# A reordered entry to the expert loop of a hybrid decoder step, with unread TensorE products in two waits

## The chip, the cores and the metric

The kernel runs on one NeuronCore of a Trainium2 chip. The metric is the device time of one execution in microseconds (us), the median of several runs. The chip's records of one more, profiled execution say where the time goes. Engines are named as in the profile: PE (TensorE; PEld are its weight loads), DVE (VectorE), ACT (ScalarE), POOL (GpSimd) and SP (SyncE, which issues most transfers).

## The reference, cut to what matters

One layer of a decoder, for a prompt of 256 tokens and 8 samples of 8 tokens, 320 rows of 1024 in all. A mixer part (attention, retention, gated MLP) comes first and is not touched by the change. The second half is a mixture of experts: each token picks 4 of 32 experts by its router logits, and the experts' outputs are added by their gates.

```python
h2 = rmsnorm(x, ln_ffn_g) * (1.0 + sc2) + sh2
...
logits = (x @ router_w) + router_b
top_v, top_i = lax.top_k(logits, TOP_K)
gates = jax.nn.softmax(top_v, axis=-1)
...
hdn = xblk @ w1[e] + b1[e]
g, up = hdn[:, :D_FF], hdn[:, D_FF:]
g = jnp.minimum(g, SWIGLU_LIMIT)
up = jnp.clip(up, -SWIGLU_LIMIT, SWIGLU_LIMIT)
act = (up + 1.0) * (g * jax.nn.sigmoid(g * SWIGLU_ALPHA))
return act @ w2[e] + b2[e]
...
x = x + g2 * f
```

An expert has 1024 x 2048 and 1024 x 1024 weights in fp32, 12.6 MB; all 32 are read.

## The kernel before

**Two stages.** Up to about 540 us the kernel runs the dense part: projections (L1598, L1601), attention, retention, the output projection and the router (L1927). From about 560 us on it loops over the experts in blocks of 64 token slots (`BLOCK`). Every expert has at least one block; an expert with more tokens has more.

**The ring.** Weights come through a ring of 8 slots of 2 MB in SBUF. An expert has 6 units (`EXPERT_UNITS`), four of w1 and two of w2. SP issues one transfer per unit (L512), waiting first on `unit_used`: unit u of the loop goes into the slot that TensorE releases with unit u. Before the loop SP loads expert 0 whole, and of expert 1 the first unit and, in two halves of 1 MB, the second (`load_half`, L485). The second half lies where the tile `T` is, so its load waits until POOL is done with `T` (`h_split` 3).

**The table.** The order of the experts and the number of blocks of each are data. VectorE works them out in some thirty small operations (L1418 to L1454) and signals `diag_ready`; a product with ones on TensorE (L2028) spreads the table over the partitions; VectorE casts it to integers into `table_i` (L1461 to L1467) and signals `table_ready`. All engines wait for that and read their loop bounds from `table_i` with a load of a value (a TENSOR_LOAD in the trace). SP reads two values per expert, the number of blocks so far (`blocks_before`, L499) and the expert (`expert_at`, L502). TensorE reads the total number of blocks (L2037) and two values per expert (L2089, L2090).

**The entry.** Beside the table three other things are made ready:

- The normalised rows `T` are cut into three bf16 parts for the exact gather: ScalarE makes the high part (L899), POOL subtracts it (L700, `h_rest`), ScalarE makes the middle part (L905, for the samples also L907), POOL subtracts that (L708, `h_split`). Each is done for three tiles in the order 2, 0, 1 (`SPLIT_ORDER`), and the L708 stand behind all L700. The gather of the second block waits for `h_split` 3.
- The first block's rows are gathered (L1966), copied out (L934), turned on TensorE (`turn(1)`, four products of L1560) and copied into `xgT` (ScalarE, L938). ScalarE does L938 ahead of its middle parts.
- SP loads the samples' gate rows (`load_rows`, eight transfers of L450), which wait for `h_split` 1 because they go into `T`'s third tile. ScalarE needs them (L955) before its own loop.

SP's order at the entry is: gate rows behind `h_split` 1, second half behind `h_split` 3, table, loop. TensorE's order is: gather, slots (L2023), table product behind `diag_ready`, turn, table, loop. `table_rows`, the operand of the table product, lay in the memory of `xgT`.

In the loop (`expert_block`) TensorE multiplies the block's turned rows with the four units of w1 (L2052, bank 0 and bank 1), adds biases (L2059), gathers the next block (L1978), turns, multiplies with the two units of w2 (L2079) and scatters the block before (L1994, L1999) into output banks that VectorE adds up.

Of the kernel before, what the change touches and what calls it, by code (L numbers as in the profile page):

```python
# [36 lines left out]
NEXP, TOPK = 32, 4  # L37
# [49 lines left out]
ORDER_AT = MAX_BLOCKS + 2 + NEXP  # L87
# [59 lines left out]
def build(nc, ctx, ins, outs):  # L147
# [30 lines left out]
    table_i = sb("table_i", [1, ORDER_AT + NEXP], I32)  # L178
# [109 lines left out]
    table_rows = cut(1536, 4, MAX_BLOCKS)  # L288
# [90 lines left out]
    def used(name):  # L379
        return aux_used[AUX_AT[name] % AUX_BANKS]  # L380
# [27 lines left out]
    def _(sp):  # L408
# [85 lines left out]
        sp.wait_ge(h_split, 3)  # L494
        load_half(1)
        sp.wait_ge(table_ready, 1)

        def blocks_before(e):
            return sp.value_load(table_i[0:1, bass.ds(MAX_BLOCKS + 1 + e, 1)], min_val=1, max_val=MAX_BLOCKS)  # L499
# [4 lines left out]
        with sp.Fori(0, NEXP // 4 - 1) as g:  # L504
            for u in range(4 * EXPERT_UNITS):
                if u % EXPERT_UNITS == 0:
                    blocks = blocks_before(4 * g + (u // EXPERT_UNITS + 1))
                e, j = divmod(u + SLOTS, EXPERT_UNITS)
                if j == 0 or u == 0:
                    expert = expert_at(4 * g + e)  # L510
                sp.wait_ge(unit_used, EXPERT_UNITS * blocks + u % EXPERT_UNITS)
                sp.dma_start(ring[:, u % SLOTS, :], ins["w_moe"][bass.ds(expert, 1), j, :, :].rearrange("a p n -> p (a n)")).then_inc(unit_in[u % SLOTS], 16)  # L512
        for u in range(4 * EXPERT_UNITS - SLOTS):
# [23 lines left out]
    def _(pool):  # L537
# [157 lines left out]
        def h_rest_of(t):  # L695

            r = ROWS[t]
            pool.wait_ge(h_high, 3)
            pool.wait_ge(gathered, 1)
            nc.gpsimd.tensor_tensor(T[0:r, t, :], T[0:r, t, :], h_parts[t][0][0:r], ALU.subtract).then_inc(h_rest, 1)  # L700
# [21 lines left out]
    def _(act):  # L722
# [235 lines left out]
        n_blocks = act.value_load(table_i[0:1, MAX_BLOCKS:MAX_BLOCKS + 1], min_val=NEXP, max_val=MAX_BLOCKS - 1)  # L958
# [22 lines left out]
    def _(dve):  # L981
# [479 lines left out]
        done(X.tensor_scalar(slot_base, table[:, 1, :], float(BLOCK), None, ALU.mult))  # L1461
        done(X.tensor_copy(table_i[0:1, 0:MAX_BLOCKS], table[0:1, 0, :]))
        done(X.tensor_copy(table_i[0:1, ORDER_AT:ORDER_AT + NEXP], table[0:1, 2, 0:NEXP]))
        X.tensor_copy(table_i[0:1, MAX_BLOCKS + 1:MAX_BLOCKS + 1 + NEXP], table[0:1, 3, 0:NEXP]).then_inc(used("table"), 1)
        aux_taken(dve, "table")
        done(X.tensor_copy(table_i[0:1, MAX_BLOCKS:MAX_BLOCKS + 1], cum_of[0:1, NEXP - 1:NEXP]))
        done(X.tensor_copy(table_i[0:1, MAX_BLOCKS + 1 + NEXP:ORDER_AT], cum_of[0:1, NEXP - 1:NEXP]), table_ready)  # L1467
# [25 lines left out]
        n_blocks = dve.value_load(table_i[0:1, MAX_BLOCKS:MAX_BLOCKS + 1], min_val=NEXP, max_val=MAX_BLOCKS - 1)  # L1493
# [62 lines left out]
    def _(pe):  # L1556
# [461 lines left out]

        gather_first()
# [5 lines left out]
        last.then_inc(aux_ready, 1)  # L2025
        pe.wait_ge(diag_ready, 1)
# [3 lines left out]
        turn(1)  # L2030
# [6 lines left out]
        n_blocks = pe.value_load(table_i[0:1, MAX_BLOCKS:MAX_BLOCKS + 1], min_val=NEXP, max_val=MAX_BLOCKS - 1)  # L2037
# [49 lines left out]
        with pe.Fori(0, NEXP // 4) as g:  # L2087
            for c in range(4):
                before = pe.value_load(table_i[0:1, bass.ds(4 * g + (MAX_BLOCKS + 1 + c), 1)], min_val=0, max_val=MAX_BLOCKS - 1)  # L2089
                through = pe.value_load(table_i[0:1, bass.ds(4 * g + (MAX_BLOCKS + 2 + c), 1)], min_val=1, max_val=MAX_BLOCKS - 1)  # L2090
                with pe.Fori(before + 1, through + 1) as i:
                    expert_block(i, g, c)
        pe.wait_ge(pick_widened, 1)
# [131 lines left out]
```

## Time and profile before

| | |
|---|---|
| median of 3 runs | 1496.12 us (1495.77 to 1498.29) |
| the profiled execution, its time | 1500.92 us |
| the profiled execution, its span (first to last instruction) | 1498.8 us |
| mean granted TensorE clock | 0.985 |
| PE busy | 1440.3 us (96%) |
| DVE, ACT, POOL busy | 639.7, 374.4, 135.5 us |
| read from HBM | 490.44 MB |

Times in rows are microseconds from the span's start. A busy PE is not a PE at its peak: matmuls are pipelined, and their ends are modelled. A written fp32 product stands as two instructions in the trace (L1598 has 336 products and 672 instructions). Of the DMA queue of SP the trace has the issue of each transfer; SPq marks these. The brackets at the end of a row give the idle time ahead of the instruction on its engine and what ended it.

### The profile page before, as it was taken

To read this page: it belongs to the slowest core of one execution; us is meant where nothing else is said; L and a number is where in the kernel's file an instruction comes from. 1 tells how busy PE (TensorE), PEld (TensorE's weight loads), DVE (VectorE), ACT (ScalarE), POOL (GpSimd) and SP (SyncE) were. 2 spreads that over 40 slices of the span, in tenths; PEclk is the share of its full clock that TensorE was granted. 3 is DMA by queue.
4 is the path that set the end of the run, shared out by engine and by line. 5 is a ranking of instruction groups with operands and counts; after the bars stand their busy time and mean duration, and the time that the engine had idled before them with its cause. 6 is when DMAs were issued, how large, how long until landed. Compare 5 with 4: busy or idle time off the path is not lost.

```text
span 1498.8 us, 21628 instructions
## 1 busy us (share of the span) xinstructions
PE 1440.3 (96%) x8358; PEld 611.8 (41%) x8359; DVE 639.7 (43%) x1052; ACT 374.4 (25%) x618; POOL 135.5 (9%) x127
## 2 busy tenths in 40 slices
PE   5999999999999969999999999999999999999998
PEld 3455565555554543333333333333333333333332
DVE  1241223664268484443443433434435334344354
ACT  2133332312242243121221221221212212212121
POOL 0000000315149420000000000000000000000000
PEclk9999999999999969999999999999999999999999
DMA  9873533353243959999999989999999999999995
GB/s 376 303 290 115 197 122 132 104 182 127 73 153 118 340 231 379 429 427 428 429 429 428 428 374 429 427 428 429 430 427 428 429 385 428 429 427 429 429 429 233
DMA packets 40957, 495.78 MB, mean 331 GB/s; under 512 B 5492, under 2 KB 6292, under 8 KB 11988
## 3 DMA queue, kind: packets, MB, share of 16 engines
q1 hardware_dynamic: 36052, 480.21, 77.5%
q0 software_dynamic: 4864, 14.98, 3.6%
q8 instruction: 30, 0.49, 0.1%
q14 instruction: 11, 0.09, 0.0%
HBM read 490.44 MB, written 4.73 MB: 330 GB/s over the span
## 4 chain that ended last, share of the span: by engine, by line
PE 87%; DMA 6%; DVE 4%; ACT 1%; issue 1%; SPq 0%; POOL 0%; DVEq 0%; POOLq 0%; ACTq 0%
PE ps L2052 29%; PE ps L1598 17%; PE ps L2079 15%; PE ps L1601 5%; DMA memory<-in_w_moe 5%; PE ps L1978 4%; PE ps L1560 4%; PE ps L1994 3%; PE ps L1576 2%; DMA memory<-in_w_dense 1%; PE ps L1999 1%; PE ps L2059 1%; DMA arena<-in_cache_v 1%; PE ps L1710 1%; PE ps L1737 1%
## 5 line engine op out<-in xcount | busy, mean ns | idle before, releaser
L2052 PE MATMUL ps<-memory,arena 128*64 128x512 f32 x2176 | 483.8, 597 | 9.7 <-DMA memory<-in_w_moe 5.8
L1598 PE MATMUL ps<-memory,xT 128*128 128x512 f32 x672 | 297.3, 597 | 1.8 <-ACT xT L785 1.5
L2052 PEld LDWEIGHTS ps<-memory,arena 128*64 128x64 f32 x2176 | 153.4, 137 | 309.3 <-issue 292.5
L2079 PE MATMUL ps<-memory,arena 128*64 128x512 f32 x1088 | 248.5, 598 | 0.1
L1598 PEld LDWEIGHTS ps<-memory,xT 128*128 128x128 f32 x672 | 124.7, 190 | 150.3 <-issue 146.9
L2079 PEld LDWEIGHTS ps<-memory,arena 128*64 128x64 f32 x1088 | 72.4, 136 | 138.2 <-issue 127.5
L1515 DVE TENSOR_SCALAR arena<-ps 128x512 f32<-128x512 f32 x34 | 23.5, 691 | 243.4 <-PE ps L2059 243.4
L934 ACT ACTIVATE xT<-ps 128x512 f32<-128x512 f32 x35 | 20.9, 599 | 317.1 <-PE ps L1978 313.4
L1523 DVE SCALAR_TENSOR_TENSOR xT<-ps,arena,mod 128x1024 f32<-128x1024 f32 x68 | 87.0, 1279 | 8.7 <-PE ps L1994 8.7
L1526 DVE TENSOR_TENSOR R<-R,xT 128x1024 f32<-128x1024 f32 x68 | 83.3, 1225 | 2.4
L1601 PE MATMUL ps<-memory,xT 128*64 128x256 f32 x672 | 80.9, 396 | 0.0
L1513 DVE TENSOR_SCALAR arena<-ps 128x512 f32<-128x512 f32 x34 | 23.5, 691 | 109.1 <-PE ps L2059 109.1
L1978 PE MATMUL ps<-W,arena 128*64 128x512 bf16 (+1 forms) x408 | 65.9, 387 | 0.0
L1601 PEld LDWEIGHTS ps<-memory,xT 128*64 128x64 f32 x672 | 48.1, 142 | 31.6 <-issue 9.8
L938 ACT ACTIVATE arena<-ps 128x512 f32<-128x512 f32 x35 | 20.9, 597 | 156.9 <-PE ps L1560 156.9
L966 ACT ACTIVATE arena<-arena 128x512 f32<-128x512 f32 x34 | 21.4, 629 | 150.2 <-DVE arena L1513 150.2
L1529 DVE SCALAR_TENSOR_TENSOR xT<-ps,arena,memory 128x512 f32<-128x512 f32 x34 | 25.5, 750 | 71.9 <-PE ps L1999 71.9
L1994 PE MATMUL ps<-xT,arena 64*128 64x512 bf16 x408 | 55.9, 380 | 0.0
L1503 DVE TENSOR_TENSOR xT<-ps,xT 128x512 f32<-128x512 f32 x34 | 23.5, 691 | 63.4 <-ACT xT L962 63.4
L761 ACT ACTIVATE memory<-ps 128x512 f32<-128x512 f32 (+1 forms) x52 | 24.9, 484 | 77.4 <-PE ps L1598 57.8
L962 ACT ACT_TABLE_LOAD x34 | 43.6, 1283 | 0.9 <-issue 0.3
L966 ACT ACT_TABLE_LOAD x34 | 43.6, 1283 | 0.6
(338 smaller groups left out, 1245.5 us busy)
## 6 DMA issues: line engine op xcount, KB each, us to landing
memory<-in_w_moe SPq DMA_DIRECT2D x191, 2048.0 KB, 20.7
memory<-in_w_dense SPq DMA_DIRECT2D x33, 2048.0 KB, 9.3
memory<-in_state POOLq DMA_DIRECT2D x8, 256.0 KB, 6.8
out_sample_retention<-memory POOLq DMA_DIRECT2D x8, 256.0 KB, 5.2
memory<-mod_rows SPq DMA_DIRECT2D x4, 512.0 KB, 8.7
memory<-in_w_moe SPq DMA_DIRECT2D x2, 1024.0 KB, 11.3
arena<-in_b POOLq DMA_DIRECT2D x9, 128.0 KB, 3.6
R<-in_x_prompt SPq DMA_DIRECT2D x1, 1024.0 KB, 10.2
```

What stands on the lines that cost most here:

```text
L962: A(y_parts[:, 0, :], ps[:, 2, :], ACT.Copy).then_inc(y_high, 1)
L966: A(g_act, g_cut, ACT.Gelu_apprx_sigmoid).then_inc(g_act_ready, 1)
L1523: X.scalar_tensor_tensor(out=halves(grown), in0=ps[:, 6:8, :], scalar=gate_last[:, t:t + 1], in1=halves(gate2[t]), op0=ALU.mult, op1=ALU.m ...
L1526: X.tensor_tensor(R[:, t, :], R[:, t, :], grown, ALU.add).then_inc(summed, 1)
L1560: return nc.tensor.transpose(out, in_, ident[0:r, 0:r], **kw)
L1576: last = mm(aux_bank(name)[32 * j:32 * j + 32, 0:128], silu_c[:, k, :], wv[:, k, 128 * j:128 * j + 128], start=(k == 0), stop=(k == KD - 1 ...
L1598: last = mm(banks[t][0], xT[:, k, t * P:t * P + P], wv[:, k, :], start=(k == 0), stop=(k == KD - 1), skip_group_check=True)
L1601: last = mm(banks[2 + a][0], xT[:, k, 2 * P:TOKENS], wv[:, k, 256 * a:256 * a + 256], start=(k == 0), stop=(k == KD - 1), skip_group_check ...
L1978: last = mm(ps[64 * a:64 * a + 64, 3, :], pick[0:rows, t, :], part[0:rows, HALF * a:HALF * a + HALF], start=(t == 0 and m == 0), stop=(t = ...
L1994: last = mm(ps[:, first + a, :], pickT[64 * a:64 * a + 64, t * P:(t + 1) * P], y_parts[64 * a:64 * a + 64, n, :], start=(n == 0), stop=(n ...
L2052: last = mm(ps[64 * a:64 * a + 64, half, :], xgT[:, k, j % 2, :], wv[:, k, HALF * a:HALF * a + HALF], start=(j % 2 == 0 and k == 0), stop= ...
L2079: last = mm(ps[64 * a:64 * a + 64, 2, :], actT[:, k, j - 4, :], wv[:, k, HALF * a:HALF * a + HALF], start=False, stop=(j == 5 and k == 3), ...
```

## The change

It touches the entry to the loop on five engines:

- **VectorE** casts the whole table with one copy of 256 values, then the total, and signals `table_ready`; the row base (`slot_base`) follows. The table's places in `table_i` move accordingly (`FIRST_AT`, `TOTAL_AT`).
- **POOL** waits for `diag_ready` too before each L700.
- **TensorE** does `turn(1)` ahead of the table product, for which `table_rows` moves to memory of its own. `keep_running` issues products whose results are never read: three in the wait for `diag_ready`, six in that for the table. The total is read behind the loop.
- **SP** issues the second half not ahead of the table but behind the loop's first unit. For this the first of the loop's groups (four experts) is written out ahead of the loop.

```diff
+ORDER_AT, FIRST_AT = 2 * MAX_BLOCKS, 3 * MAX_BLOCKS
+TOTAL_AT = FIRST_AT + NEXP
...
-    table_i = sb("table_i", [1, ORDER_AT + NEXP], I32)
+    table_i = sb("table_i", [1, 4 * MAX_BLOCKS], I32)
...
-    table_rows = cut(1536, 4, MAX_BLOCKS)
+    table_rows = cut(5056, 4, MAX_BLOCKS)
...
         load_rows(gate2[2][0:64], 10, gate2_in)
-        sp.wait_ge(h_split, 3)
-        load_half(1)
         sp.wait_ge(table_ready, 1)
...
-        with sp.Fori(0, NEXP // 4 - 1) as g:
+        def load_group(g):
+
             for u in range(4 * EXPERT_UNITS):
...
                 sp.dma_start(ring[:, u % SLOTS, :], ins["w_moe"][bass.ds(expert, 1), j, :, :].rearrange("a p n -> p (a n)")).then_inc(unit_in[u % SLOTS], 16)
+                if isinstance(g, int) and u == 0:
+                    sp.wait_ge(h_split, 3)
+                    load_half(1)
+
+        load_group(0)
+        with sp.Fori(1, NEXP // 4 - 1) as g:
+            load_group(g)
...
             pool.wait_ge(gathered, 1)
+            pool.wait_ge(diag_ready, 1)
             nc.gpsimd.tensor_tensor(T[0:r, t, :], T[0:r, t, :], h_parts[t][0][0:r], ALU.subtract).then_inc(h_rest, 1)
...
-        done(X.tensor_scalar(slot_base, table[:, 1, :], float(BLOCK), None, ALU.mult))
-        done(X.tensor_copy(table_i[0:1, 0:MAX_BLOCKS], table[0:1, 0, :]))
-        done(X.tensor_copy(table_i[0:1, ORDER_AT:ORDER_AT + NEXP], table[0:1, 2, 0:NEXP]))
-        X.tensor_copy(table_i[0:1, MAX_BLOCKS + 1:MAX_BLOCKS + 1 + NEXP], table[0:1, 3, 0:NEXP]).then_inc(used("table"), 1)
+        done(X.tensor_copy(table_i[0:1, :], aux_bank("table")[0:1, 0:4 * MAX_BLOCKS]))
+        done(X.tensor_copy(table_i[0:1, TOTAL_AT:TOTAL_AT + 1], cum_of[0:1, NEXP - 1:NEXP]), table_ready)
+        X.tensor_scalar(slot_base, table[:, 1, :], float(BLOCK), None, ALU.mult).then_inc(used("table"), 1)
         aux_taken(dve, "table")
-        done(X.tensor_copy(table_i[0:1, MAX_BLOCKS:MAX_BLOCKS + 1], cum_of[0:1, NEXP - 1:NEXP]))
-        done(X.tensor_copy(table_i[0:1, MAX_BLOCKS + 1 + NEXP:ORDER_AT], cum_of[0:1, NEXP - 1:NEXP]), table_ready)
...
+        def keep_running(n):
+
+            for _ in range(n):
+                mm(ps[:, 0, 0:3 * BLOCK], ones, pick_first.rearrange("p t s -> p (t s)"), start=True, stop=True)
+
...
         last.then_inc(aux_ready, 1)
+        turn(1)
+        keep_running(3)
         pe.wait_ge(diag_ready, 1)
...
            start=True, stop=True).then_inc(aux_ready, 1)
-        turn(1)
+        keep_running(6)
...
         pe.wait_ge(table_ready, 1)
-        n_blocks = pe.value_load(table_i[0:1, MAX_BLOCKS:MAX_BLOCKS + 1], min_val=NEXP, max_val=MAX_BLOCKS - 1)
```

On TensorE, from the gather of the first rows to the first read inside the loop, the order before was as follows (`ps<-consts,xT` with `xg_rows` is the turn, L2028 the table product, `aux_used0` to `aux_used2` stand for VectorE being done with the small tables):

```order
L2023 MATMUL ps<-consts,arena 32x64 x2
L2028 MATMUL ps<-arena,consts 128x256 [waits aux_used0,diag_ready]
L1560 MATMUL ps<-consts,xT 128x128 [waits xg_rows]
L1560 MATMUL ps<-consts,xT 128x128 x3
L2037 TENSOR_LOAD table_i [waits b1_split,aux_used0,y_clean,aux_used2,aux_used1,table_ready]
L2037 ISA x2
L2087 UNCONDITIONAL_BRANCH
L2087 ISA
L2089 TENSOR_LOAD table_i
```

It now is:

```order
L2033 MATMUL ps<-consts,arena 32x64 x2
L1565 MATMUL ps<-consts,xT 128x128 [waits xg_rows]
L1565 MATMUL ps<-consts,xT 128x128 x3
L2027 MATMUL ps<-arena,consts 128x192 x3
L2040 MATMUL ps<-arena,consts 128x256 [waits aux_used0,diag_ready]
L2027 MATMUL ps<-arena,consts 128x192 x6
L2098 UNCONDITIONAL_BRANCH [waits b1_split,aux_used0,y_clean,aux_used2,aux_used1,table_ready]
L2098 ISA
L2100 TENSOR_LOAD table_i
```

The turn went ahead of the table product, products of L2027 stand on both sides of that, and one load of a value is gone from ahead of the loop.

On SP, from the gate rows to the first unit of the loop and what follows it, the order before was:

```order
L450 DMA memory<-mod_rows 8x1024 [waits h_split]
L450 DMA memory<-mod_rows 8x1024 x7
L485 DMA memory<-in_w_moe 128x2048 [waits h_split]
L504 UNCONDITIONAL_BRANCH [waits table_ready]
L504 ISA
L499 TENSOR_LOAD table_i
L499 ISA x2
L502 ISA
L502 TENSOR_LOAD table_i
L502 ISA x2
L511 REGISTER_ALU
L512 ISA [waits unit_used]
```

It now is:

```order
L451 DMA memory<-mod_rows 8x1024 [waits h_split]
L451 DMA memory<-mod_rows 8x1024 x7
L498 TENSOR_LOAD table_i [waits table_ready]
L498 ISA x2
L501 TENSOR_LOAD table_i
L501 ISA x2
L511 REGISTER_ALU
L512 ISA [waits unit_used]
L512 DMA memory<-in_w_moe 128x4096
L486 DMA memory<-in_w_moe 128x2048 [waits h_split]
```

The half (L485, now L486) and its wait went from ahead of the table to behind the first unit, and the branch into the loop is gone from here.

On VectorE, from the last row of the table to the slots, the order before was (L1414 picks the second block's slots):

```order
L1454 SCALAR_TENSOR_TENSOR arena<-consts,arena 128x64 [waits dve_step]
L1455 SCALAR_TENSOR_TENSOR arena<-consts,arena 128x32 [waits diag_ready]
L1414 TENSOR_TENSOR arena<-consts,arena 128x192 [waits dve_step]
L1461 TENSOR_SCALAR arena<-ps 128x64 [waits aux_ready]
L1462 CAST table_i<-ps 1x64 [waits dve_step]
L1463 CAST table_i<-ps 1x32 [waits dve_step]
L1464 CAST table_i<-ps 1x32 [waits dve_step]
L1466 CAST table_i<-arena 1x1 [waits aux_used0]
L1467 CAST table_i<-arena 1x1 [waits dve_step]
L1470 TENSOR_TENSOR arena<-ps,arena 32x320 [waits slots_turned,table_ready]
```

It now is:

```order
L1462 SCALAR_TENSOR_TENSOR arena<-consts,arena 128x64 [waits dve_step]
L1463 SCALAR_TENSOR_TENSOR arena<-consts,arena 128x32 [waits diag_ready]
L1422 TENSOR_TENSOR arena<-consts,arena 128x192 [waits dve_step]
L1469 CAST table_i<-ps 1x256 [waits aux_ready]
L1470 CAST table_i<-arena 1x1 [waits dve_step]
L1471 TENSOR_SCALAR arena<-ps 128x64 [waits table_ready]
L1475 TENSOR_TENSOR arena<-ps,arena 32x320 [waits slots_turned,aux_used0]
```

Four casts became one, one cast of a single value is gone, and the row base went behind `table_ready`. Line numbers in the prediction are those of the kernel before.

## Rows read from the trace of the kernel before

**Rows 1.** The chain that ended last, 610 to 1500: start, us, what.
```profile
840.56 34.91 DMA memory<-in_w_moe
...
1169.74 32.78 DMA memory<-in_w_moe
```

**Rows 2.** TensorE's waits in 835 to 880: total us, times, longest.
```profile
PE ps L2052 <- DMA memory<-in_w_moe: 3.8, 4, 1.2
```

**Rows 3.** Windows: us, busy PE, PEld, DVE, ACT, POOL, then clock, DMA share, GB/s.
```profile
600.00:700.00 100.00, 99.99 (x569) 34.97 (x567) 43.03 (x66) 22.84 (x30) 0.00 (x0) 1.00 1.01 428
...
890.00:900.00 10.00, 10.00 (x49) 3.27 (x47) 3.49 (x9) 2.78 (x4) 0.00 (x0) 1.00 0.59 226
```

**Rows 4.** Timeline of SP's queue, 560 to 568: start, us, what is issued.
```profile
560.71 2.65 SPq L450 DMA_DIRECT2D memory<-mod_rows  x8
564.88 0.36 SPq L485 DMA_DIRECT2D memory<-in_w_moe  x1
567.23 0.38 SPq L512 DMA_DIRECT2D memory<-in_w_moe  x1
```

**Rows 5.** Timeline of POOL, 545 to 561.
```profile
545.75 6.32 POOL L700 TENSOR_TENSOR memory<-memory,W 64x1024 f32<-64x1024 f32 x3 [3.73 <-PE ps L1966]
558.57 2.12 POOL L708 TENSOR_TENSOR W<-memory,W 64x1024 bf16<-64x1024 f32 x1 [6.50 <-ACT W L907]
```

**Rows 6.** Timeline of ScalarE, 555 to 556.
```profile
555.81 0.60 ACT L938 ACTIVATE arena<-ps 128x512 f32<-128x512 f32 x1 [8.95 <-PE ps L1560]
```

**Rows 7.** Timeline of VectorE, the table's rows, 545 to 554.
```profile
545.88 2.10 DVE L1448 TENSOR_TENSOR arena<-arena 128x1 f32<-128x1 f32 x1
...
548.01 2.08 DVE L1449 TENSOR_SCALAR arena<-consts,arena 128x64 f32<-128x64 f32 x1
...
550.12 2.02 DVE L1450 SCALAR_TENSOR_TENSOR arena<-consts,arena 128x64 f32<-128x64 f32 x1
...
553.17 0.28 DVE L1454 SCALAR_TENSOR_TENSOR arena<-consts,arena 128x64 f32<-128x64 f32 x1
```

**Rows 8.** Instructions on `table_i`: count, ns min/median/max, first and last start.
```profile
L499 SPq TENSOR_LOAD <-table_i x31: 262/273/490, 565.5 to 1436.1; - x31
...
L2037 PEldq TENSOR_LOAD <-table_i x1: 490/490/490, 556.8 to 556.8; - x1
...
L2089 PEldq TENSOR_LOAD <-table_i x32: 297/302/318, 557.9 to 1459.2; - x32
```

**Rows 9.** Timeline of VectorE, the table's casts and the slots, 555 to 557.
```profile
555.02 0.21 DVE L1462 CAST table_i<-ps 1x64 int32<-1x64 f32 x1
...
555.87 0.14 DVE L1467 CAST table_i<-arena 1x1 int32<-1x1 f32 x1
...
556.05 0.48 DVE L1470 TENSOR_TENSOR arena<-ps,arena 32x320 bf16<-32x320 f32 x1
```

**Rows 10.** Timeline of VectorE, three operations beside POOL elsewhere.
```profile
418.28 5.36 DVE L1218 TENSOR_SCALAR stat<-stat 128x8 f32<-128x8 f32 x1
...
454.14 0.69 DVE L1273 TENSOR_TENSOR memory<-ps,memory 128x512 f32<-128x512 f32 x1
...
561.44 3.43 DVE L1480 COPY arena<-arena 128x3 f32<-128x3 f32 x1 [2.36 <-ACT arena L953]
```

**Rows 11.** TensorE: chain (511.80, 570.02), timeline, and the window 555 to 560.
```profile
511.80 7.06 PE ps L1598 x16
...
545.51 0.86 PE L2023 MATMUL ps<-consts,arena 128*32 128x128 f32 x12
...
553.51 1.21 PE L2028 MATMUL ps<-arena,consts 32*128 32x256 f32 x2 [7.13 <-DVE arena L1454]
...
554.65 1.11 PE L1560 MATMUL ps<-consts,xT 128*128 128x128 f32 x4
...
559.66 9.91 PE L2052 MATMUL ps<-memory,arena 128*64 128x512 f32 x32 [3.89 <-issue]
...
570.02 7.02 PE ps L2052 x32
...
555.00:560.00 5.00, 1.11 (x6) 0.67 (x6) 3.23 (x11) 4.14 (x5) 1.44 (x1) 0.50 0.00 2
```

More of the change, by code:

```diff
@@ L84 @@
 MAX_BLOCKS = 64
-ORDER_AT = MAX_BLOCKS + 2 + NEXP
+ORDER_AT, FIRST_AT = 2 * MAX_BLOCKS, 3 * MAX_BLOCKS
+TOTAL_AT = FIRST_AT + NEXP
 OFF_GRID = 0.4717
@@ L493, in _ @@
         load_rows(gate2[2][0:64], 10, gate2_in)
-        sp.wait_ge(h_split, 3)
-        load_half(1)
         sp.wait_ge(table_ready, 1)
         def blocks_before(e):
-            return sp.value_load(table_i[0:1, bass.ds(MAX_BLOCKS + 1 + e, 1)], min_val=1, max_val=MAX_BLOCKS)
+            return sp.value_load(table_i[0:1, bass.ds(FIRST_AT + e, 1)], min_val=1, max_val=MAX_BLOCKS)
         def expert_at(place):
             return sp.value_load(table_i[0:1, bass.ds(ORDER_AT + place, 1)], min_val=0, max_val=NEXP - 1)
-        with sp.Fori(0, NEXP // 4 - 1) as g:
+        def load_group(g):
             for u in range(4 * EXPERT_UNITS):
@@ L957, in _ @@
         act.wait_ge(table_ready, 1)
-        n_blocks = act.value_load(table_i[0:1, MAX_BLOCKS:MAX_BLOCKS + 1], min_val=NEXP, max_val=MAX_BLOCKS - 1)
+        n_blocks = act.value_load(table_i[0:1, TOTAL_AT:TOTAL_AT + 1], min_val=NEXP, max_val=MAX_BLOCKS - 1)
         act.wait_ge(y_clean, 1)
@@ L1492, in _ @@
         dve.wait_ge(table_ready, 1)
-        n_blocks = dve.value_load(table_i[0:1, MAX_BLOCKS:MAX_BLOCKS + 1], min_val=NEXP, max_val=MAX_BLOCKS - 1)
+        n_blocks = dve.value_load(table_i[0:1, TOTAL_AT:TOTAL_AT + 1], min_val=NEXP, max_val=MAX_BLOCKS - 1)
         dve.wait_ge(sample_spread, 2)
@@ L2088, in _ @@
             for c in range(4):
-                before = pe.value_load(table_i[0:1, bass.ds(4 * g + (MAX_BLOCKS + 1 + c), 1)], min_val=0, max_val=MAX_BLOCKS - 1)
-                through = pe.value_load(table_i[0:1, bass.ds(4 * g + (MAX_BLOCKS + 2 + c), 1)], min_val=1, max_val=MAX_BLOCKS - 1)
+                before = pe.value_load(table_i[0:1, bass.ds(4 * g + (FIRST_AT + c), 1)], min_val=0, max_val=MAX_BLOCKS - 1)
+                through = pe.value_load(table_i[0:1, bass.ds(4 * g + (FIRST_AT + 1 + c), 1)], min_val=1, max_val=MAX_BLOCKS - 1)
                 with pe.Fori(before + 1, through + 1) as i:
                     expert_block(i, g, c)
+        n_blocks = pe.value_load(table_i[0:1, TOTAL_AT:TOTAL_AT + 1], min_val=NEXP, max_val=MAX_BLOCKS - 1)
         pe.wait_ge(pick_widened, 1)
```

## The prediction, made before the changed kernel had run

> **What bounds the kernel now.** I read the chain that ended last first, then TensorE's waits and windows of the expert loop, then the stretch 540 to 570 engine by engine. In the loop the chain is TensorE, except for two pieces that are transfers of expert weights: one issued at 840.56 that lands 34.9 us later, and one at 1169.74 [rows 1]. Ahead of the first landing, at 875.5, TensorE waits four times for weights, 3.8 us together [rows 2]. The transfers meanwhile run without a break at 428 GB/s; only after that landing does the stream fall, to 226 GB/s in 890 to 900 [rows 3]: the eight slots are full and SP waits for TensorE to release one. So until 875 the stream of weights sets the pace, with TensorE 3.8 us ahead of it, and what comes after hangs on that landing: the later releases, the second landing at 1202.5 and the last blocks keep their distance from it. **What moves the end is when the stream starts**, not when TensorE enters the loop, as long as TensorE loses no more than 3.8 us against the stream.
>
> The stream starts with the half unit that SP issues at 564.88; the first unit of the loop follows at 567.23 [rows 4]. SP reaches the half by waiting for POOL: eight row loads at 560.71 wait for the first of the three L708, the half for the last. POOL's three L708 wait for ScalarE's parts (L905, L907), and ScalarE stood behind its copy L938, which waits for the turn on TensorE [rows 5, 6]; that turn stands behind the table product, and this waits for VectorE's diag_ready. VectorE is late there because POOL runs its three L700 at the same time: L1448 to L1450 take 2.10, 2.08 and 2.02 us, each ending just after one L700, where their like without POOL takes 0.28 (L1454) [rows 5, 7].
>
> **The change, part by part.** *POOL's subtractions wait for diag_ready.* L1449 and L1450 fall to 0.28; L1448 is narrower and I give it 0.2 (0.28 at most). Of 6.20 us 0.76 stay: diag_ready comes 5.4 us earlier, at 553.45 - 5.4 = 548.0. The memset ahead of them is not moved. POOL then starts its three L700 at about 548.1, not at 545.75: 2.3 us later, ending at 548.1 + 6.32 = 554.4.
>
> *The turn ahead of the table product.* ScalarE's copy L938 waits for it, so it goes from 555.81 to about 547.5: L2023 ends at 546.4 and a turn takes 1.11 [rows 11]. The parts L905 and L907 then follow each L700 by 1 to 2 us, and POOL finds its first L708 ready when the last L700 ends. Its idle 6.50 us [rows 5] is gone: first L708 from 554.4 to 556.5, where it ended at 560.69, so 4.2 us earlier. The other two end at 558.6 and 560.7. Next in line is POOL itself, six subtractions without a break.
>
> *SP.* It wakes at 556.5 for the eight row loads, 2.65 us [rows 4]: done at 559.15. It no longer waits for the third L708 ahead of the table. From the end of the half's issue (565.24) to the first unit it took 1.99 us, of which 0.25 was loop entry ahead of the first read of the table, at 565.5 [rows 4, 8]. The first group stands in line now, so I take 1.74 (1.99 at most): first unit at 560.9. The half follows when the third L708 ends, at 560.7, so at about 561.3, inside the first unit's 2 MB, which take 4.9 us at 428 GB/s. The same bytes now stream from 560.9, in another order, and not from 564.88: **4.0 us earlier**. The half is not added to the stream, for it headed it before too.
>
> *The table in one copy.* Two operations stand ahead of table_ready in place of six. A copy of 64 took 0.21 and one of 1 element 0.14 (L1467) [rows 9]; by these, 256 take about 0.4. But POOL now works beside them. The scan and the pick after diag_ready read two operands in SBUF, as L1448 did, so the pick ends after the first L700, at 550.3. A copy from PSUM is not held: L1273 takes 0.69 with POOL at work [rows 10]. The one-element copy reads SBUF and no row shows one beside POOL: from 0.14 to the end of the second L700 (552.3). I take the latter, the nearest rows being L1448 to L1450. Table ready at 552.4 (550.9 if free), against 556.02; after it the row base (0.2) and L1470 (0.48): 553.1 (551.7). SP wants the table only at 559.15.
>
> *TensorE's loads and products.* Its first matmul came 3.1 us after L1470 [rows 9, 11]. The load of the block count is moved behind the loop; from its start to the next load's was 1.1 us, of which 0.2 stays, as the first read of the table takes 0.49 and a later one 0.30 [rows 8]. So 2.2 us, and entry at 555.3 (553.9). At the end that load lies beside the last block's products. The unread products: 16 instructions of L1598 make 8 products of 512 columns in 7.06 us [rows 11], so one of 192 columns takes 0.33 and nine 3.0 us at 2.4 GHz, twice that at 1.2. Three lie in the wait for diag_ready, six in the wait for the table; at 1.2 GHz turn, products and table (1.21) in a row would end at about 554.6 and hold entry to 556.8. Nothing but the first block waits for that.
>
> What they may give: the first block's first 32 instructions took 9.91 us where the next 32 took 7.02, 2.9 us, at a granted clock of 0.50 (1.2 GHz) [rows 11]. If the clock held, TensorE would be 2.9 us further ahead of a stream that it already waits for, so I count nothing. The Trainium skill ("TensorE: Matmul & The Clock Gate", the section on HAM oscillation) says that gaps drop the clock and that a kernel should avoid them. By it alone the sum would hold those 2.9 us too; the waits for weights speak against it, and the rival "TensorE paces" has that result.
>
> **Sum:** nothing from clock, copies and loads, 4.0 from the stream. The profiled execution took 1500.92 (span 1498.8), so 1496.9; the median of the runs is 4.8 lower, so 1496.12 - 4.0 = **1492.1**.
>
> **Rivals.** *A, the forecast,* 3.3 to 4.6 us: chance 0.66.
>
> *B, TensorE's first release takes over from SP.* The first unit needs its slot released, 16 instructions into the block. At 2.4 GHz they take 3.5 us (half of 7.02), at 1.2 about 7. With entry at 555.3 and the lower clock all through: 562.3; with the products late, 556.8 + 7 = 563.8. Then the stream starts 1.1 to 2.6 us early: 1493.5 to 1495.0. For it: the clock was 0.50 there, and TensorE still idles 2 to 5 us ahead of entry. Against: the gap was longer before. Chance 0.15.
>
> *C, TensorE paces after all:* entry 4.4 to 5.8 us early and up to 2.9 of clock, 8.7 in all: 1487.4 to 1491.7. Against: the four waits, and 428 GB/s before and after each. Chance 0.08.
>
> *D, slower: POOL starves VectorE.* POOL now has six subtractions in a row. L1480, a copy of 3 elements, took 3.43 us through two L708, and L1218 5.36 us for 8 elements with POOL at work [rows 10]. If the pick is held so until 560.7, it ends at 561.1, the table at 561.7, L1470 at 562.5, entry at 564.7, and the first release at 571.1 (6.4 later as before, 9.91 less 3.5): the stream starts 6.2 us late, 1502.3. It decides from a table ready later than about 555.6: entry 558.5, release at 564.9, no gain. Against: the same three L700 let one operation of VectorE through after each. The Trainium skill ("SBUF — State Buffer", the section Who interferes with whom) has the rule behind it: VectorE operations with two SBUF inputs contend with GpSimd operations that read SBUF, and the loser blocks for the whole instruction. The trace agrees (2.10 us for one element); it speaks against moving six of them beside the table. Chance 0.06.
>
> *E, the stream's start is not worth its distance:* a hole later in the first group, for SP now issues 24 units from straight code, or transfers slowed beside other work. One like that of 890 to 900 (226 of 428 GB/s, so 4.7 us) would take it all: 1496.8. No row speaks for it. Chance 0.05.
>
> **Chances and range.** A measurement of this kernel tells about 0.2%, 3.0 us, from no change. Faster by more: nearly all of A, all of C, little of B, 0.74. Within: B's rest, A's low edge, most of E, 0.19. Slower: D and a part of E, 0.07. The range reaches from half of C, 1489.5, over A to B's end and a little of E, 1495.2. A alone: 1491.5 to 1492.8, and a us of spread between runs either side.
>
> **What would show it.** Right: L1448 to L1450 together under 0.9 us; the first L708 ending near 556.5; SP's row loads there, its first loop unit near 560.9 and the half behind it; a landing near 871.5 with TensorE waiting for it, longer than 3.8 us in all; the rest shifted alike. Wrong: an unshifted first landing, or none that TensorE waits for (C); a first unit right after TensorE's 16th instruction (B); a pick over 4 us (D); under 428 GB/s between 575 and 870 (E). That the unread products are needed for the gain would also be wrong, unless the first unit is seen waiting for TensorE.

## The result, and the profile after

The changed kernel takes 1502.09 us (median of 20 runs, 1497.80 to 1505.16) where the kernel before takes 1496.62 (20 runs). The ratio is 1.0029, 95% interval 1.0018 to 1.0040: **slower by 4.3 us (2.7 to 6.0)**. (The medians lie 5.5 apart, inside that interval; sizes below go by the ratio.) The forecast was 1492.1, faster by 4.0, with a range of 1489.5 to 1495.2. It was wrong in sign, and the measurement lies outside the range.

One warning on reading the two profiles. The executions differ by some us in the dense layers ahead of the change, which it leaves alone: TensorE's first product of the first gather starts at 538.42 in the changed kernel and at 540.55 in this execution of the kernel before.

```profile
540.55 1.12 PE L1966 MATMUL ps<-memory,arena 128*64 128x512 f32 x2 [1.38 <-DVE arena L1422]
```

So everything below is told as a distance from that product, the gather. From the gather to the end of the span the kernel before takes 1498.8 - 540.55 = 958.3 us and the changed one 1499.5 - 538.42 = 961.1: 2.8 more, although its span is only 0.7 longer.

The timeline of the changed kernel, 538 to 567 (start, us, engine and line; POOL is GpSimd; L708 and L716 are its subtractions, L700 and L708 before; L1422 is the pick, L1469 to L1475 the casts of the table, the row base and the slots, L2063 the expert products):

```profile
538.42 5.25 PE L1971 MATMUL ps<-memory,arena 128*64 128x512 f32 x12 [1.39 <-DVE arena L1430]
...
543.95 0.26 DVE L1457 TENSOR_SCALAR arena<-consts,arena 128x64 f32<-128x64 f32 x1
544.24 0.28 DVE L1458 SCALAR_TENSOR_TENSOR arena<-consts,arena 128x64 f32<-128x64 f32 x1
...
545.55 0.29 DVE L1462 SCALAR_TENSOR_TENSOR arena<-consts,arena 128x64 f32<-128x64 f32 x1
...
546.01 6.28 POOL L708 TENSOR_TENSOR memory<-memory,W 64x1024 f32<-64x1024 f32 x3 [6.12 <-DVE arena L1462]
546.13 10.53 DVE L1422 TENSOR_TENSOR arena<-consts,arena 128x192 bf16<-128x192 f32 x1
...
552.25 2.12 POOL L716 TENSOR_TENSOR W<-memory,W 64x1024 bf16<-64x1024 f32 x1
...
554.33 2.12 POOL L716 TENSOR_TENSOR mod<-memory,W 128x1024 bf16<-128x1024 f32 x1
554.39 2.65 SPq L451 DMA_DIRECT2D memory<-mod_rows  x8
...
556.40 2.23 POOL L716 TENSOR_TENSOR low<-memory,W 128x1024 bf16<-128x1024 f32 x1
...
556.58 0.41 DVE L1469 CAST table_i<-ps 1x256 int32<-1x256 f32 x1
...
557.02 0.14 DVE L1470 CAST table_i<-arena 1x1 int32<-1x1 f32 x1
...
557.46 0.48 DVE L1475 TENSOR_TENSOR arena<-ps,arena 32x320 bf16<-32x320 f32 x1
...
560.39 8.71 PE L2063 MATMUL ps<-memory,arena 128*64 128x512 f32 x32 [11.59 <-issue]
...
565.87 0.38 SPq L512 DMA_DIRECT2D memory<-in_w_moe  x1
...
566.31 0.42 SPq L486 DMA_DIRECT2D memory<-in_w_moe  x1
```

Read it against [rows 4, 5, 7]. The placement is quick now: L1457 and L1458 take 0.26 and 0.28 where their like took 2.08 and 2.02. GpSimd's six subtractions stand without a break from 546.01 to 558.63. And VectorE's pick, 0.36 us of work when nothing disturbs it, begins 0.12 us after the first of them and ends at 556.66, behind the fifth. The table is ready at 557.16, 18.7 us after the gather; in the kernel before it was ready at 15.5 (556.01 by [rows 9]). SP has sent its gate rows by 557.04 and could go on; instead it sends the first unit at 565.87, once TensorE, which enters at 560.39, has released a slot, and the half right behind it. Before, the half headed the stream 24.3 us after the gather; now the stream starts at 27.4. That is 3.1 us late.

The same in windows of the changed kernel (columns as in [rows 3]): no expert weights move from 550 to 565; the 54 GB/s in between are the gate rows.

```profile
550.00:555.00 5.00, 0.00 (x0) 0.00 (x0) 5.00 (x1) 3.15 (x5) 5.00 (x4) 0.85 0.00 0
555.00:560.00 5.00, 0.00 (x0) 0.00 (x0) 4.60 (x10) 0.00 (x0) 3.63 (x2) 0.50 0.18 54
560.00:565.00 5.00, 4.61 (x14) 1.44 (x16) 1.59 (x5) 3.90 (x6) 0.00 (x0) 0.63 0.01 3
565.00:570.00 5.00, 5.00 (x27) 1.57 (x25) 1.45 (x6) 0.64 (x1) 0.00 (x0) 1.00 0.64 203
```

From there on nothing is new. From 575 to 870 the transfers move 428 GB/s, as in [rows 3], so rival E of the prediction, a slower stream, is not what happened. The chain of the changed kernel has the landing and the late transfer of [rows 1] again:

```profile
841.02 35.11 DMA memory<-in_w_moe
...
1170.36 32.88 DMA memory<-in_w_moe
```

The first lands at 876.13, 310.3 us after the stream started at 565.87 and 623.4 before the end of the span. In the kernel before these two are 875.47 - 564.88 = 310.6 and 1498.8 - 875.47 = 623.3. The distances hold; only the start moved.

### The profile page after: what moved, and what is told of

The parts are those of the page before. It is cut to its first block, busy times and chain, and to the rows that moved or that the text cites. A ratio compares the mean times of both kernels' runs of the same rounds, so it can differ in the third digit from the quotient of the medians.

```text
span 1499.5 us, 21650 instructions
## 1 busy us (share of the span) xinstructions
PE 1442.8 (96%) x8376; PEld 614.2 (41%) x8377; DVE 641.8 (43%) x1049; ACT 374.6 (25%) x618; POOL 134.5 (9%) x127
## 4 chain that ended last, share of the span: by engine, by line
PE 86%; DMA 8%; DVE 4%; ACT 1%; issue 1%; SPq 0%; POOL 0%; DVEq 0%; POOLq 0%; ACTq 0%
PE ps L2063 28%; PE ps L1603 18%; PE ps L2090 15%; DMA memory<-in_w_moe 7%; PE ps L1606 5%; PE ps L1983 4%; PE ps L1565 4%; PE ps L1999 3%; PE ps L1581 2%; DMA memory<-in_w_dense 1%; PE ps L2004 1%; PE ps L2070 1%; PE ps L1715 1%; PE ps L1742 1%; DVE arena L1422 1%
## 5 line engine op out<-in xcount | busy, mean ns | idle before, releaser
L2063 PE MATMUL ps<-memory,arena 128*64 128x512 f32 x2176 | 482.9, 596 | 18.3 <-issue 11.6
L2063 PEld LDWEIGHTS ps<-memory,arena 128*64 128x64 f32 x2176 | 152.9, 137 | 317.4 <-issue 299.2
L942 ACT ACTIVATE xT<-ps 128x512 f32<-128x512 f32 x35 | 20.9, 598 | 319.8 <-PE ps L1983 315.9
L974 ACT ACTIVATE arena<-arena 128x512 f32<-128x512 f32 x34 | 21.4, 629 | 153.5 <-DVE arena L1518 153.5
L946 ACT ACTIVATE arena<-ps 128x512 f32<-128x512 f32 x35 | 20.9, 597 | 148.1 <-PE ps L1565 147.9
L1581 PE MATMUL ps<-memory 128*32 128x128 f32 x768 | 29.0, 316 | 16.5 <-DMA memory<-in_w_dense 15.1
```

The lines of the kernel that those rows point to most:

```text
L1581: last = mm(aux_bank(name)[32 * j:32 * j + 32, 0:128], silu_c[:, k, :], wv[:, k, 128 * j:128 * j + 128], start=(k == 0), stop=(k == KD - 1 ...
L2063: last = mm(ps[64 * a:64 * a + 64, half, :], xgT[:, k, j % 2, :], wv[:, k, HALF * a:HALF * a + HALF], start=(j % 2 == 0 and k == 0), stop= ...
```

## The experiments

The theory after the result: one operation of VectorE, the pick, is held by GpSimd's unbroken run of six, the table waits behind it, TensorE behind the table, SP's first unit behind TensorE. The rivals: GpSimd's new wait as such, the unread products and the clock, or the new order on SP. Each run compares with runs of the kernel before on the same chip. The table gives, from each profile, the distance from the gather (us) of: the table ready, TensorE's first expert product, SP's half, SP's first unit, and the end of the span; then the ratio of the times. Each distance comes from one execution. A second profile of the kernel before (e14) and one of e2 (e15) end at 958.5 and 962.1, against 958.3 and 961.4 in the table, so a difference of under 0.7 us at the end says nothing.

| kernel | table | TensorE | half | unit | end | ratio (95%) |
|---|---|---|---|---|---|---|
| before | 15.5 | 19.1 | 24.3 | 26.7 | 958.3 | 1 |
| changed | 18.7 | 22.0 | 27.9 | 27.4 | 961.1 | 1.0029 (1.0018 to 1.0040) |
| e1 pick behind the table | 8.9 | 21.4 | 27.4 | 27.0 | 960.2 | 1.0020 (1.0007 to 1.0034) |
| e2 no wait on GpSimd | 21.3 | 24.7 | 29.1 | 28.6 | 961.4 | 1.0032 (1.0014 to 1.0049) |
| e3 no products | 18.7 | 22.0 | 27.7 | 27.3 | 960.5 | 1.0024 (1.0013 to 1.0035) |
| e4 half put back | 18.8 | 22.1 | 20.2 | 29.0 | 959.9 | 1.0007 (0.9994 to 1.0021) |
| e5 pick behind the slots | 8.9 | 12.1 | 20.9 | 20.4 | 953.6 | 0.9971 (0.9958 to 0.9985) |
| e6 pick early | 8.9 | 12.1 | 20.9 | 20.4 | 953.9 | 0.9965 (0.9952 to 0.9978) |
| e7 GpSimd's wait alone | 19.4 | 23.0 | 20.2 | 28.4 | 958.9 | 1.0008 (0.9993 to 1.0022) |
| e8 e6, unit ahead of rows | 8.9 | 12.1 | 20.2 | 16.0 | 951.8 | 0.9961 (0.9944 to 0.9979) |
| e9 e6, no products | 9.8 | 13.1 | 20.8 | 20.4 | 953.5 | 0.9961 (0.9948 to 0.9975) |
| e10 e8, no products | 9.8 | 13.1 | 21.7 | 18.3 | 957.7 | 0.9968 (0.9955 to 0.9982) |
| e11 wait for the table | 8.8 | 12.0 | 22.2 | 21.8 | 955.1 | 0.9982 (0.9966 to 0.9999) |
| e12 e6, half put back | 8.9 | 12.1 | 20.2 | 22.2 | 954.9 | 0.9967 (0.9954 to 0.9981) |
| e13 a gap on GpSimd | 10.4 | 13.7 | 21.6 | 21.2 | 954.6 | 0.9964 (0.9946 to 0.9981) |

**e1, the pick moved behind the casts of the table.**

```diff
-        pick_slots()
         aux_filled(dve, "table")
...
         aux_taken(dve, "table")
+        pick_slots()
         dve.wait_ge(slots_turned, 1)
```

> The changed kernel with the one-hot pick of VectorE moved behind the casts of the table. Theory (the pick is held through five subtractions of GpSimd, 10.5 us, and the table waits behind it): the table is ready by 548.5 to 552 instead of 557.2, SP is then the last one, the first unit of the loop goes out some 5 to 7 us ahead of the changed kernel's (20.5 us behind the end of the gather instead of 27.5), and the kernel takes 1491 to 1494 us, 2.5 to 5.5 under the kernel before. Rival 1 (the unread products or the new order on SP cost the time): the table comes early all the same, but the time stays at 1500 to 1503. Rival 2 (the end does not follow the start of the stream): first unit early, time unchanged within 1.5 us.

The table came as early as expected, and nothing was won by it, so the first experiment missed. Its timeline says why:

```profile
551.02 9.10 DVE L1422 TENSOR_TENSOR arena<-consts,arena 128x192 bf16<-128x192 f32 x1
...
560.15 0.48 DVE L1474 TENSOR_TENSOR arena<-ps,arena 32x320 bf16<-32x320 f32 x1
...
563.24 8.80 PE L2062 MATMUL ps<-memory,arena 128*64 128x512 f32 x32 [11.06 <-issue]
```

The hold only moved by one place. TensorE's wait ahead of the loop is for the slots too (`for name in ("lg2", "pos", "slots", "table"): aux_taken(pe, name)`), and the subtraction on the slots, L1474, now stood behind the pick: it ended at 560.63, and TensorE entered 2.6 us later (2.5 in the changed kernel, 560.39 against 557.94).

**e2, GpSimd's wait for diag_ready taken out; e7, that wait alone added to the kernel before.**

```diff
-            pool.wait_ge(diag_ready, 1)
```

> The changed kernel without GpSimd's wait for diag_ready. Theory: the three first subtractions fall on the four last operations of the placement again, as before, so diag_ready comes 4 to 5.5 us later than in the changed kernel, and the pick then still meets the other three; the table is no earlier than in the changed kernel by more than 2 us, and the time is 1497 to 1503 us. Rival (the added wait itself makes the loss): the time goes back to the kernel before's or under it, 1492 to 1497.

> The kernel before with nothing but GpSimd's wait for diag_ready added. Theory (the wait turns two runs of three subtractions into six back to back, and the pick meets them all): the pick starts 7.7 us behind the gather and ends at 18, the table is ready at 20 instead of 15.5, the first unit goes out at 28 to 30 with the half ahead of it at 20.3, which counts as a stream that starts 1.5 to 3 us later than before: 1498.5 to 1500.5 where before takes 1497.4. Rival (the wait is harmless, it is the rest of the change that costs): 1495.5 to 1497.5.

Either part by itself makes the table late. Without the wait (e2) the first subtractions meet the placement again, but the turn now comes early, so the other three follow at once, and a one-element operation of the placement is held through five. That is another operation than expected (the pick comes later and takes 0.36 us), and diag_ready comes 12 us later than in the changed kernel, not 4 to 5.5; only the time is as forecast:

```profile
545.79 6.29 POOL L707 TENSOR_TENSOR memory<-memory,W 64x1024 f32<-64x1024 f32 x3 [3.71 <-PE ps L1970]
...
545.94 10.32 DVE L1455 TENSOR_TENSOR arena<-arena 128x1 f32<-128x1 f32 x1
...
552.04 2.13 POOL L715 TENSOR_TENSOR W<-memory,W 64x1024 bf16<-64x1024 f32 x1
```

With the wait alone (e7) the table product, and the turn behind it, come early as well, and the pick is held as long as in the changed kernel, 10.53 us:

```profile
546.83 10.53 DVE L1415 TENSOR_TENSOR arena<-consts,arena 128x192 bf16<-128x192 f32 x1
```

What both have, and the kernel before has not, is six subtractions in a row: before, GpSimd stood idle for 6.50 us between the third and the fourth [rows 5], and the rest of the table's work went through in that gap. e7's time can't be told from no change: its table is 3.9 us late, but its half goes out ahead of the hole.

**e3, without the unread products.**

```diff
-        keep_running(3)
...
-        keep_running(6)
```

> The changed kernel without the nine unread products. Theory (late table): no change within 1 us against the changed kernel, 1500 to 1503, since TensorE waits for the table for over 7 us after the last of them. Rival (clock): without them TensorE's first 16 products of the loop run at another granted clock, and their release moves by 1 to 4 us, the time with it.

As the theory said: nothing but noise, so the products are no cause of the loss. They don't change the clock much either, as TensorE waits so long after them: in the 5 us from about its entry the granted clock is 0.70 without them (565 to 570) and 0.63 with them (560 to 565).

**e4, the half put back ahead of SP's wait for the table.**

```diff
+        sp.wait_ge(h_split, 3)
+        load_half(1)
         sp.wait_ge(table_ready, 1)
...
-                if isinstance(g, int) and u == 0:
-                    sp.wait_ge(h_split, 3)
-                    load_half(1)
```

> The changed kernel with the load of the second half of unit 1 put back ahead of SP's wait for the table. Theory (late table, and with the half behind the first unit the queue stands empty until then): the half (1024 KB, 2.4 us at 428 GB/s) goes out by 559 and is through before the first unit, so the stream ends 2.0 to 2.6 us earlier than in the changed kernel: 1498.5 to 1500.5. Rival (the order on SP makes the whole loss): the time goes down to the kernel before's 1496.6 or under. Rival (the half's place is worth nothing): within 1 us of the changed kernel.

The time came down by about as much as expected, to a ratio that is unclear against the kernel before. In the profiled execution the end comes 1.2 us earlier, not 2.4. The first unit itself is 1.5 us later: TensorE's first 16 products take 6.8 us, where the changed kernel's take 5.5, at a granted clock of 0.50 in the 5 us from its entry, where the changed kernel has 0.63. From the first unit to the landing it is then 308.0 us (308.2 in the kernel before), where the changed kernel, with the half behind the first unit, has 310.3. So with a late table the new order on SP costs the cover that the half gave. That is likely a part of the loss (the intervals of e4 and the changed kernel just overlap); e4 alone doesn't exclude that it is the whole of it. The experiments below do: e5, e6 and e13 keep the new order and gain, and e12, with the old order and an early table, is no better than e6.

**e5, the pick behind the subtraction on the slots as well; e6, the pick right behind the first block's pick, ahead of the placement.** The edit of e6 (e5 puts the same line behind `aux_taken(dve, "slots")`):

```diff
         X.tensor_tensor(pick_first, iota...is_equal).then_inc(first_picked, 1)
+        pick_slots()
...
-        pick_slots()
         aux_filled(dve, "table")
```

> The changed kernel with the one-hot pick behind VectorE's subtraction on the turned slots as well: e1 left it ahead of that, and TensorE waited there for the slots until 18.8 us behind the start of the gather. Theory (the hold of the pick is passed on through whatever stands behind it and TensorE waits for): table by 9 and slots by 10 us behind the gather, TensorE's first expert product by 13, the first unit of the loop at 20 to 21 (27.5 in the changed kernel, 26.7 before, with half a unit sent at 24.3 there), and the time 1492 to 1495 us where the kernel before takes 1497.4. Rival (the subtraction on the slots, which reads SBUF too, is held by GpSimd itself): slots at 13.9 or later, TensorE's entry at 16 to 21, the first unit at 21 to 27, and the time 1495 to 1500.

> The changed kernel with the one-hot pick right behind that of the first block, ahead of the placement, where GpSimd stands still. Theory: the pick takes 0.4 us, everything up to diag_ready comes 0.4 us later, table by 9.4, first unit at 20 to 21 us behind the gather, and the time 1492 to 1495 us where the kernel before takes 1497.4 (ratio 0.9965 to 0.9985). Rival (order on SP or products cost the time): 1498 to 1502.

Moving one instruction of 0.36 us turns a loss of 4.3 us into a gain of 4.3 (e5) and 5.2 (e6). The timeline and the chain of e6:

```profile
542.24 0.35 DVE L1422 TENSOR_TENSOR arena<-consts,arena 128x192 bf16<-128x192 f32 x1
...
551.09 0.14 DVE L1469 CAST table_i<-arena 1x1 int32<-1x1 f32 x1
...
552.60 7.85 DVE L1480 TENSOR_TENSOR arena<-arena 128x12 f32<-128x12 f32 x1
...
554.49 7.09 PE L2062 MATMUL ps<-memory,arena 128*64 128x512 f32 x32 [1.81 <-issue]
...
562.83 0.38 SPq L512 DMA_DIRECT2D memory<-in_w_moe  x1
...
837.90 35.07 DMA memory<-in_w_moe
```

GpSimd still holds an operation, L1480 for 7.85 us, but TensorE's entry and SP's first unit don't wait for that one. (Work behind it reaches TensorE later: there it costs 0.35 us of idle time, at 573.) The landing, at 872.97, is 310.1 us behind the first unit and 623.3 ahead of the end of the span (1496.3), as in both kernels above.

**e13, a gap made on purpose:** GpSimd waits for the pick behind its first subtraction.

```diff
             pool.wait_ge(diag_ready, 1)
+            if t != SPLIT_ORDER[0]:
+                pool.wait_ge(picked, 1)
```

> The changed kernel with GpSimd waiting for the pick behind its first subtraction, so that it stands still there until the pick is through. Theory (the held operation goes as soon as GpSimd leaves a gap): the pick ends 9.8 to 10.2 us behind the gather, about 2.4 us after it began, the table is ready by 10.8, GpSimd's six end at 20.6 instead of 20.2, the first unit goes out at 20.7 to 21.2, and the ratio to before is 0.997 to 0.999. Rival (it is the pick's own length beside other SBUF work, not GpSimd's unbroken run): the pick takes 4 us or more all the same, and the time stays over the kernel before's.

```profile
545.91 2.12 POOL L710 TENSOR_TENSOR memory<-memory,W 64x1024 f32<-64x1024 f32 x1 [6.11 <-DVE arena L1464]
546.03 2.21 DVE L1424 TENSOR_TENSOR arena<-consts,arena 128x192 bf16<-128x192 f32 x1
...
548.42 4.21 POOL L710 TENSOR_TENSOR memory<-memory,W 128x1024 f32<-128x1024 f32 x2 [0.39 <-DVE arena L1424]
```

Same place, same operation, same first subtraction: 2.21 us instead of 10.53, for 0.39 us of GpSimd's time. So the length is not the pick's own; it is that of GpSimd's work without a gap. And as e5, e6 and e13 keep every other part of the change (the early turn, the table in one copy, the products, SP's order with the first group written out) and gain, none of these makes the loss by itself.

**e11, GpSimd waits for the table instead of diag_ready.**

```diff
-            pool.wait_ge(diag_ready, 1)
+            pool.wait_ge(table_ready, 1)
```

> The changed kernel with GpSimd waiting for table_ready instead of diag_ready; the pick stays where it is. Theory (nothing is wrong with the place of the pick so long as GpSimd stands still then): the pick takes 0.4 us, the table is ready 9.3 us behind the gather, GpSimd starts 1.8 us later than in the changed kernel, the gate rows go out at 17.8 and the first unit at 22.2 us, 2.1 us ahead of the kernel before's half: ratio to before 0.9975 to 0.9995. Rival (the six subtractions back to back cost by themselves): 1.000 or more.

The pick stays where the change has it and takes 0.36 us, as GpSimd stands still. The gain is 2.7 us (0.1 to 5.1). In the profiles its first unit and its end come 1.3 and 1.1 us behind e6's, as GpSimd starts 1.4 later (8.9 us behind the gather, not 7.6).

**e12, e6 with the half put back; e9, e6 without the products.**

> e6 with the second half of unit 1 put back ahead of SP's wait for the table, where the kernel before had it. Theory: GpSimd's last subtraction ends at 20.1 us behind the gather and the half goes out at 20.2, the first unit behind the reads of the table at 22.2, while the half takes 2.4 us on the queues; so the stream starts 0.2 us ahead of e6's and is as long: no difference to e6 that can be measured (within 1 us). Rival (the new order on SP brings a part of the gain): over 1.5 us slower than e6.

> e6 without the nine unread products. Theory (SP, which sends its first unit 20.45 us behind the gather, sets the start of the stream): TensorE enters at the same 12.1, its first sixteen products may run at 1.2 GHz and take 6.8 us as in e4 instead of 3.9 as in e8, which ends at 18.9, still ahead of SP: no change within 1 us of e6, ratio to before 0.996 to 0.998. Rival (the products bring the gain by the clock): slower than e6 by 2 us or more.

Both are e6 within their intervals. With an early table neither the order of the half nor the products are worth anything that can be measured. The products do what they say: in e6 the granted clock is 1.00 in 551 to 555, ahead of TensorE's entry, and in e9 0.50 in 546 to 550, at the same distance from the gather. But SP sets the first unit at 20.4 either way.

**e8, e6 with the first unit ahead of the gate rows on SP; e10, e8 without the products.**

```diff
-        sp.wait_ge(h_split, 1)
-        load_rows(gate2[2][0:64], 10, gate2_in)
         sp.wait_ge(table_ready, 1)
...
                 if isinstance(g, int) and u == 0:
+                    sp.wait_ge(h_split, 1)
+                    load_rows(gate2[2][0:64], 10, gate2_in)
                     sp.wait_ge(h_split, 3)
```

> e6 with the eight loads of gate rows moved behind the first unit of the loop on SP, ahead of the second half. Theory (the stream's start sets the end): SP is free to send the first unit when TensorE releases it, 16 to 18.5 us behind the gather instead of 20 to 21, and the time is another 2 to 4 us under e6's: 1489 to 1492. Rival (from here on something else bounds, such as the landing of the half or TensorE's release): within 1 us of e6. Rival (the gate rows now come late for ScalarE ahead of its loop): slower than e6.

> e8 without the nine unread products. In e8 TensorE's release sets the first unit (16.0 us behind the gather). Theory (there the clock counts): if the granted clock is at its lower level at the entry, as it was in e4, the release comes 3 us later, the first unit at 19, and the time is 1 to 3 us over e8's. Rival (the clock is high at the entry without them too): first unit at 16.0 and the time of e8.

In e8 the first unit goes out 4.5 us earlier than in e6, yet the end is only 2.1 earlier in the profiles, and by the times the two can't be told apart. The timeline and a window of e8 show what was given back:

```profile
551.16 0.36 SPq L510 DMA_DIRECT2D memory<-in_w_moe  x1
551.58 2.85 SPq L451 DMA_DIRECT2D memory<-mod_rows  x8
...
561.39 0.63 ACT L963 ACTIVATE memory<-memory 64x512 f32<-64x512 f32 x1 [4.52 <-DMA memory<-mod_rows]
...
560.00:565.00 5.00, 1.87 (x10) 0.41 (x6) 0.69 (x1) 2.55 (x4) 0.00 (x0) 1.00 1.03 425
```

The rows, now issued behind 2 MB of weights, land 7.2 us after the last of them is issued (554.13 to 561.36); ScalarE waits 4.52 us for them ahead of its loop, and TensorE, behind ScalarE and VectorE, is busy for 1.87 of 5 us. The landing then comes 313.2 us behind the first unit, 3.1 more than in e6, and that takes back most of the 4.5. This was the third rival of that run, in part. In e10 the products matter at last, as TensorE releases the first unit there: 18.3 us behind the gather against 16.0. In the times (0.9968 and 0.9961, intervals that overlap) it doesn't show. (The profiled execution of e10, the slowest of its 14, ends 5.9 us behind e8's, more than those 2.3; ScalarE waits 6.88 us for the rows in it.)

**e14 and e15, the kernel before and e2 profiled once more** (one execution each, 1502.73 and 1502.21 us).

> The kernel before, profiled once more. If what lets an operation of VectorE through between two subtractions of GpSimd is fixed by the program, its three operations ahead of diag_ready take 2.1, 2.1 and 2.0 us again. If it is a matter of chance, one of them takes 4.1 or 6.2 us this time.

> e2 profiled once more: there the same one-element operation, at the same place against the same three subtractions, took 10.3 us. Fixed by the program: 10.3 us again. Chance: another of 2.1, 4.2, 6.2, 8.3, 10.3 us.

```profile
547.54 6.27 POOL L700 TENSOR_TENSOR memory<-memory,W 64x1024 f32<-64x1024 f32 x3 [3.72 <-PE ps L1966]
547.68 6.15 DVE L1448 TENSOR_TENSOR arena<-arena 128x1 f32<-128x1 f32 x1
```

This is the kernel before, unchanged, in e14. L1448 was not let through after the first L700, as in [rows 7]; it was held to the end of the third, 6.15 us, and L1449 and L1450 were then free. In e15 an operation was held for 10.36 us, again through five. So the program doesn't fix that an operation slips in between two subtractions. The three together take 6.2 us in the one execution and 6.7 in the other, so that their sum hardly shows the difference.

## Why the prediction was wrong, point by point

- *What bounds the kernel: the start of the stream.* Right. In the changed kernel, e2, e6 and e13 the first unit goes out at 565.87, 569.23, 562.83 and 559.52, and the landing of the chain follows 310.0 to 310.3 us later in each. The loss came through the same term as the gain that was forecast.
- *diag_ready 5.4 us earlier, the turn early, GpSimd's idle gone.* Right to a tenth. diag_ready at 7.4 us behind the gather where it was 12.9; the first L716 ends at 554.37, 15.95 behind the gather, and the forecast's 556.5 was 15.95 behind that of before. SP's row loads start there.
- ***"The pick ends after the first L700, at 550.3."* This step failed.** That is 9.75 us behind the gather; the pick ended at 18.2. I took L1448 to L1450, each let through after one subtraction, for how GpSimd and VectorE share, and set aside the two rows that said otherwise, L1480 through two subtractions and L1218 for 5.36 us [rows 10]. L1218 ended at 423.64, and the run of three GpSimd operations beside it at 423.60: in the same trace an operation had been held to the end of a whole run. e14, with L1448 held to the end of its run, shows that the three were no rule. What the kernel before has is a bound: GpSimd's run ended after three, so the hold was at most 6.3 us however it fell. The change removes that bound in the same stroke with which it removes the idle time of GpSimd that I booked as the gain. GpSimd's rows beside L1218 in the kernel before:

```profile
418.00 3.75 POOL L640 TENSOR_TENSOR memory<-memory,consts 64x1024 f32<-64x1024 f32 x2
421.71 1.89 POOL L607 TENSOR_TENSOR memory<-memory,consts 128x1024 f32<-128x1024 f32 x1
```

- *The one-element copy held to 552.3.* Wrong, and harmless: it takes 0.14 us beside GpSimd in e6, and the subtraction on the slots its 0.48. With the pick out of the way the table is ready 8.9 us behind the gather, not 11.85.
- *"SP wants the table only at 559.15."* True of SP, but TensorE wanted it too: the first unit needs TensorE's release, and that comes 8.7 us behind the table here. This chain stood in rivals B and D and not in the sum.
- *Rival D* had the mechanism and the chain, at a chance of 0.06. That its time (1502.3) comes so near is luck: it held the pick to the sixth subtraction and put the stream 6.2 us late, where it was 3.1. In the trace the pick stayed blocked over four ends of GpSimd's subtractions and went at the fifth, 10.53 us for 0.36 us of work. The Trainium skill ("SBUF — State Buffer", the section Who interferes with whom) says that VectorE with two SBUF inputs contends with GpSimd where that reads SBUF, that the shared port pair is an exclusive lock, and that whoever issues first has it for the whole instruction while the other fully blocks. The trace agrees that it blocks fully, but not for one instruction alone; it is the measured hold that has to be counted.
- *Clock and products counted at nothing.* Right where SP sets the first unit (e9), and in the changed kernel, where TensorE waits for the table long after the products (e3).
- *The sum of 4.0.* With the hold gone it holds: e6 sends its first unit 20.45 us behind the gather, where the forecast's 560.9 was 20.35, and its ratio of 0.9965 (0.9952 to 0.9978) takes in the forecast's 0.9973.

e5, e6, e8, e9, e10, e12 and e13 beat both kernels and can't be told from one another; e6 without the products (e9) is the one with the least in it.

## What to carry to other kernels

Before an engine's idle gap is closed, list what another engine gets done in that gap: what GpSimd gains, VectorE can lose as a hold. Put VectorE work of the kinds that were held here (most of it with two operands in SBUF) ahead of a run of GpSimd's, or behind everything that others wait for, or leave a gap in the run; 0.4 us of gap was enough here. And one trace in which an operation slips through three times is one sample, so bound such a hold by the whole run of the other engine.

## What the runs showed of the hardware that was not expected

- In the changed kernel, in e1 to e12 and in e15 the held operation ended just behind the fifth of GpSimd's six subtractions, whether it began at the first or in the second, and whether it had 1 or 192 elements in a row. In e13, behind the gap, one ended with the second subtraction (0.46 us, to 550.56, instead of 0.17). Why at the fifth and not at an earlier boundary, and why the kernel before let one through at each of three in one execution and at none in another, stays open.
- VectorE's operations with one operand in PSUM (the cast of the table, 0.41 us; the slots, 0.48) and, from SBUF to SBUF, the cast of one element (0.14) and the reduction ahead of L1480 (0.17) were not held beside GpSimd in e6.
- The eight small row loads behind one unit of weights kept ScalarE waiting for 4.52 us (e8) and 6.88 us (e10).
